# A hybrid mixer and expert layer: recurrence products re-ordered, gates one level later, routing order on ScalarE, warm-up products, split waits

### Which function is being tuned?

```python
h = rms_norm(x, norm_mix)
proj = h @ w_in
# group A: 4 heads of 64 channels, a decay recurrence over 1024 tokens
def step(state, inp):
    r_t, w_t, k_t, v_t, kk_t, b_t = inp
    sa = einsum('bhvk,bhk->bhv', state, kk_t)
    state = state * w_t[:, :, None, :] - sa[..., None] * b_t[:, :, None, :] + v_t[..., None] * k_t[:, :, None, :]
    return state, einsum('bhvk,bhk->bhv', state, r_t)
...
x = x + concat([o_a, o_b, o_c]) @ w_out        # o_b gated delta rule, o_c gated linear recurrence
h = rms_norm(x, norm_ffn)
# choose one of 4 groups, then 2 of its 8 experts, for each token; 32 experts of width 256
hid = silu(x_blk @ w_gate[e]) * (x_blk @ w_up[e])
y = hid @ w_down[e]                            # weighted by the gates and added to x
out = rms_norm(x, norm_final)
```

### Which lines change?

In the recurrence of each chunk, the product of end keys and values (`kht`, `vt`) is issued after the rhs product and no longer before the projection, and the next chunk's score product (`ak`, `vt`) after the chunk's last product. The next pass's gates on ScalarE follow the copies of level 0; squares, logarithm, root and the corresponding work of TensorE and VectorE move one level on. In routing, ScalarE copies the turned tile 1 before it squares tile 2's first half. In the experts, TensorE starts with five products whose result is not used, the up product waits for each half of the turned rows apart, and GpSimd reads the number of extra blocks ahead of its wait for the scatters.

```diff
                         heads(bank[0], 0, kr[n % 2][:, i, 0, :], st[:, i, :], start=False).then_inc(S["c1"], 1)
-                        heads(bank[2], 0, kht[:, i, :], vt[:, i, :], stop=False)
                         between(i, 0)
                         at(pe, n, "rh", i + 1)
                         heads(bank[1], 0, upd[:, i, :], rhs[:, i % 2, :]).then_inc(S["c2"], 1)
-                        if i + 1 < NCH:
-                            heads(bank[0], 0, ak[:, i + 1, 0, :], vt[:, i + 1, :], stop=False)
+                        heads(bank[2], 0, kht[:, i, :], vt[:, i, :], stop=False)
                         between(i, 1)
                         at(pe, n, "u", i + 1)
                         heads(bank[2], 0, nht[:, i, :], us[:, i, :], start=False).then_inc(S["c3"], 1)
+                        if i + 1 < NCH:
+                            heads(bank[0], 0, ak[:, i + 1, 0, :], vt[:, i + 1, :], stop=False)
...
                     def in_levels(lv):
-                        if more and lv == 1:
+                        if more and lv == 2:
                             key_sum(n + 1)
...
                         raw_out(n + 1, R_, 2)
-                        gates(n + 1)
                     for lv in range(5):
                         ...
                         if more:
                             if lv == 0:
+                                gates(n + 1)
+                            if lv == 1:
                                 key_squares(n + 1)
-                            if lv == 2:
+                            if lv == 3:
                                 key_log(n + 1)
-                            if lv == 3:
+                            if lv == 4:
                                 key_root(n + 1)
-                            if lv == 4:
                                 decays(n + 1, (0, 1))
...
-                        if more:
-                            (scan, before, to_end, key_gate, key_scaled)[lv](n + 1)
+                        if more and lv:
+                            (scan, before, to_end, key_gate)[lv - 1](n + 1)
+                        if more and lv == 4:
+                            key_scaled(n + 1)
...
                 for i in range(NT):
-                    square(i, 0)
+                    if i != 2:
+                        square(i, 0)
                     if i:
                         for b in range(2):
                             turned(i - 1, b)
+                    if i == 2:
+                        square(i, 0)
...
-            def further(eng, body, first=None):
+            def further(eng, body, first=None, until=None):
                 n = eng.value_load(self.extra[0:1, NOV:NOV + 1], min_val=0, max_val=NOV)
+                if until:
+                    until()
...
                 turns(pool, body)
-                for b in range(2):
-                    pool.wait_ge(SC[b], 16 * (E // 2))
+
+                def scattered():
+                    for b in range(2):
+                        pool.wait_ge(SC[b], 16 * (E // 2))
...
-                further(pool, over, lambda: pool.wait_ge(O["lists"], 1))
+                further(pool, over, lambda: pool.wait_ge(O["lists"], 1), scattered)
...
-            def pe_up(pe, b, w, gb, sem):
+            def pe_up(pe, b, w, gb, sem, ta, tv, n):
                 for kt in range(KT):
+                    if kt % 4 == 0:
+                        pe.wait_ge(tv if kt else ta, n)
...
             def _(pe):
+                for _ in range(5):
+                    pe.matmul(bank[7][:], self.con("ident"), self.cons[:, 0:HALF], start=True, stop=True)
                 pe.wait_ge(GA[0], 16)
                 pe_turn(pe, 0, S["turn"])
```

More of the change, by code:

```diff
@@ L2090, in _ @@
                 pe.wait_ge(WL[0], 48)
-                pe.wait_ge(S["ta"], 1)
-                pe.wait_ge(S["tv"], 1)
-                pe_up(pe, 0, 0, 0, S["gu"])
+                pe_up(pe, 0, 0, 0, S["gu"], S["ta"], S["tv"], 1)
                 pe.wait_ge(GA[1], 16)
@@ L2102, in body @@
                             pe.wait_ge(WL[(j + 1) % NR], 48 * (it + 1 + (j + 1) // NR))
-                            pe.wait_ge(S["ta"], e + 2)
-                            pe.wait_ge(S["tv"], e + 2)
-                            pe_up(pe, (j + 1) % 2, (j + 1) % NR, (j + 1) % 2, S["gu"])
+                            pe_up(pe, (j + 1) % 2, (j + 1) % NR, (j + 1) % 2, S["gu"], S["ta"], S["tv"], e + 2)
                         pe.wait_ge(S["hid"], e + 1)
@@ L2125, in over @@
                     pe.wait_ge(V["w"], 48 * b + 48)
-                    pe.wait_ge(V["ta"], b + 1)
-                    pe.wait_ge(V["tv"], b + 1)
-                    pe_up(pe, 0, 0, 0, V["gu"])
+                    pe_up(pe, 0, 0, 0, V["gu"], V["ta"], V["tv"], b + 1)
                     pe.wait_ge(V["hid"], b + 1)
```

### What does the profiler show before the change?

How to read it: one execution, slowest core, us unless ns; L and a number is a source line. 1 busy time by engine, 2 the same in 40 slices (tenths; PEclk the granted TensorE clock), 3 DMA queues, 4 the chain that set the end, 5 groups by cost and what they waited for, 6 DMA issues and landing times. The chain is left out here.

```text
span 1355.7 us, 22652 instructions
## 1 busy us (share of the span) xinstructions
PE 1234.9 (91%) x9265; PEld 729.5 (54%) x9265; DVE 550.1 (41%) x1092; ACT 377.7 (28%) x687; POOL 110.0 (8%) x164
## 2 busy tenths in 40 slices
PE   6999889898999999999999998996999999999930
PEld 4444756565777476575856754553444444444410
DVE  3227644445301375656857544442111111111118
ACT  4264424242223251624416221111111111111103
POOL 0000000000000010100101000002222222222100
PEclk9999999999999999999999998997999999999975
DMA  5200000003000201101105043006899988898527
GB/s 220 68 0 14 22 18 2 2 2 104 10 1 1 79 18 32 32 17 31 33 9 206 5 145 124 31 17 232 286 325 326 324 316 318 309 324 319 201 103 301
DMA packets 114162, 167.04 MB, mean 123 GB/s; under 512 B 11286, under 2 KB 96796, under 8 KB 108956
## 3 DMA queue, kind: packets, MB, share of 16 engines
q1 hardware_dynamic: 104860, 148.98, 31.5%
q0 software_dynamic: 9216, 16.80, 3.3%
HBM read 157.34 MB, written 25.18 MB: 135 GB/s over the span
## 5 line engine op out<-in xcount | busy, mean ns | idle before, releaser
L750 PE MATMUL bank<-hT_or_x,w_three 128*128 128x512 f32 x384 | 177.8, 599 | 4.1 <-ACT gdn_raw L653 2.1
L2072 PE MATMUL bank<-w_gate_up_early,lru_w_or_z 128*128 128x512 f32 x256 | 115.7, 606 | 1.8 <-DVE lru_w_or_z L2183 1.8
L2072 PE MATMUL bank<-mixT,lru_w_or_z 128*128 128x512 f32 x256 | 112.5, 592 | 0.0
L750 PEld LDWEIGHTS bank<-hT_or_x,w_three 128*128 128x128 f32 x384 | 68.9, 192 | 70.0 <-issue 66.4
L2146 ACT ACTIVATE lru_w_or_z<-bank 128x512 f32<-128x512 f32 x32 | 19.1, 597 | 275.2 <-PE bank L2066 275.2
L1097 PE MATMUL bank<-hT_or_x,w_three 128*128 128x512 f32 x192 | 89.9, 607 | 0.0
L2221 DVE COPY ex_hid_t<-bank 128x256 f32<-128x256 f32 x32 | 13.6, 425 | 187.7 <-PE bank L2077 187.7
L2072 PEld LDWEIGHTS bank<-w_gate_up_early,lru_w_or_z 128*128 128x128 f32 x256 | 49.6, 194 | 64.6 <-issue 64.6
L2072 PEld LDWEIGHTS bank<-mixT,lru_w_or_z 128*128 128x128 f32 x256 | 48.6, 190 | 61.2 <-issue 61.2
L1092 PE MATMUL bank<-arena 64*64 64x64 f32 x1280 | 62.5, 222 | 6.0 <-ACT arena L1401 5.3
L603 POOL TENSOR_TENSOR gdn_work<-gdn_work,cons_sb 128x512 f32<-128x512 f32 x8 | 12.8, 1622 | 647.9 <-ACT gdn_work L675 647.9
(11 more groups left out here) (395 smaller groups left out, 1912.4 us busy)
## 6 DMA issues: line engine op xcount, KB each, us to landing
w_gate_up_early<-moe_w_gate SPq DMA_DIRECT2D x16, 1024.0 KB, 5.6
w_gate_up_early<-moe_w_up SPq DMA_DIRECT2D x16, 1024.0 KB, 10.2
w_down_early<-moe_w_down SPq DMA_DIRECT2D x16, 1024.0 KB, 12.1
mixT<-moe_w_gate SPq DMA_DIRECT2D x16, 1024.0 KB, 5.7
mixT<-moe_w_up SPq DMA_DIRECT2D x16, 1024.0 KB, 10.3
ex_w_down<-moe_w_down SPq DMA_DIRECT2D x16, 1024.0 KB, 12.1
w_three<-w_in SPq DMA_DIRECT2D x18, 512.0 KB, 3.8
fin_y<-expert_rows SPq DMA_DIRECT2D x8, 1024.0 KB, 13.3
```

The source lines that it names most:

```text
L750: ins = pe.matmul(self.bank[b0 + half][:], wqkv[:, m, kt, :], self.hT[:, kt, half * HALF:(half + 1) * HALF], start=kt == 0, stop=kt == KT - 1)
L2072: ins = pe.matmul(bank[gb][:], xt[:, b, kt, :], W[w][0][:, kt, :], start=kt == 0, stop=kt == KT - 1)
```

### How long did it take before?

| | |
|---|---|
| median of three runs | 1356.2 us (1353.93 to 1357.15) |
| profiled execution: time, span | 1357.68 us, 1355.7 us |
| PE busy | 1234.9 us (91%) |
| PE waits: state update L1608; copies L1401; copies L1387 | 10.8 us (28 times); 5.3 (24); 5.1 (4) |
| PE waits: first gathered rows; routing copies L1800 | 8.0 us (once); 4.3 (twice) |
| granted PE clock, 288 to 294 us (levels of the third pass) | 0.72 of full |
| granted PE clock, 821 to 825 us (routing) | 0.50 |
| granted PE clock, 915 to 930 us; 930 to 935 us (experts' start) | 0.50; 0.55 |
| last scatter, GpSimd | starts at 1302.07 us, 0.98 us |
| first load of the final stage, SyncE | starts at 1312.51 us |

### What happened to the run time?

Run time went down by 0.79%.

The changed kernel takes 1344.51 us (median of six, 1342.93 to 1348.32), the kernel before in the same runs 1355.63 us (1353.93 to 1357.15). The ratio is 0.9921, with a 95% interval of 0.9906 to 0.9937: 10.7 us won (8.5 to 12.7) by the ratio; the medians lie 11.1 us apart. The profiled executions are 1355.7 us (before) and 1341.9 us (after) long, 13.8 us apart: the first (timed 1357.68 us) lies above the six timed ones of its kernel, the second (1343.8 us) is the third fastest of its six.

What follows compares the result with a forecast made beforehand. TensorE was taken to set the pace almost everywhere, so only its idle or slow time and the hand-over could be won. Terms of 6, 1, 3.5, 4 and 2 us sum to 16.5, 15 taken: 1341 us, 1334 to 1349.

Steps and rivals of the forecast that it cites:

- Recurrence, forecast 6 us: Recurrence chunks: moving the end-key product and the next score product into waits shortens TensorE's path, about 6 us won.
- the term of 32 chunks x 0.2 us: Recurrence: eight chunks in four passes each win the 0.21 us from 316.99 to 317.20, about 6 us.
- Gates one level later, forecast 1 us: Levels: the 1.54 us wait ends, later waits of 0.9 and 0.8 us come; mostly the third pass wins, 1 us.
- Routing, forecast 3.5 us: Routing: of TensorE's 3.61 us copy wait 2.7 us come back, 4 if the clock holds; the slot product awaits VectorE.
- Experts' start, forecast 4 us: Experts' start: warm-up products fill 8.01 us idle and raise the clock, split wait starts the first half: 4 us.
- Register read, forecast 2 us: Hand-over after the experts: GpSimd's earlier register load gives an estimated 2 us at the end.
- The strongest way to slower: ScalarE waits at levels two and four drop the clock each pass, late warm-ups delay gathers' use: 1360 us; slower 0.03.
- Late warm-up products, its other half: Experts' start: late warm-ups delay the use of the gathers; no size of its own, part of the 1360 us case.

Runs made afterwards that it cites:

- run 35: No run's label but a count: the unchanged kernel before, executed 35 times beside the four single-part kernels, 1350.44 to 1358.58 us.
- the first four experiments: The kernel before with one part each: end-key product moved, 1350.86 us; levels moved, 1353.17 us; routing order changed, 1352.72 us; warm-up products added, 1353.04 us.

### Why the time came inside the forecast range, and which terms missed

The forecast was 1341 us (1334 to 1349), faster, from a sum of 16.5 us of which 15 were taken; measured were 1344.51 us and 10.7 us won (8.5 to 12.7). Direction and range held; the gain was forecast some 4 us too large. The main cause of the gain is that TensorE, the engine that sets the pace, waits less on its chain and works less at half clock. The two profiled executions, 1355.7 and 1341.9 us long, lie 13.8 us apart. Of these about 7.4 are shorter waits: 3.3 in the recurrence's chunks, 1.05 in the levels, 1.16 in routing, 1.17 by the split waits, 0.68 by the earlier register read, less 0.44 by which the warm-up products outlast the gather, and some tenths beside. About 6.4 are granted clock: 1.55 in the third pass's levels, 2.57 in routing, 4.0 at the experts' start, less 1.70 lost in the last down product. The shorter waits came in every profiled kernel that had the edits for them. Much of the clock did not, so it is in part luck that the sum landed in its range.

By their ratios, the four parts that were run alone won 3.9 us (the end-key product), 2.0 (the levels), 2.6 (the routing order) and 2.0 (the warm-up products), each uncertain by 1.5 to 2 us either way. The split waits, the register read and the score product's move were not run alone; what is said of them is read from timelines.

- **Recurrence, forecast 6 us: the mechanism was right, the size was not.** In a chunk of the kernel before, TensorE issued the state product, then the product of end keys and values (the end-key product), then full-size products of the next pass's projection (gate products in the last pass); the rhs product had to wait for all of them although its input was ready. The step that failed is the term of 32 chunks x 0.2 us: it took the whole 0.21 us between the end-key product and the projection as won. A chunk shrank by 0.12 us (2.81 to 2.69), and the chunks gave 3.3 us. The projection now starts 0.26 to 0.27 us after the state product begins, while the end-key product had started 0.17 us after it: a small product behind another small one started sooner than a full-size one does, and that 0.10 us had been hidden in the 0.21. The Trainium skill, "TensorEngine Tiling (Array Packing)", section "Key Properties", says that changing the tiling mode drains TensorE; the 0.27 us from a product in the 64x64 mode to one in the 128x128 mode, against 0.17 within the mode, is in line with it. The weight load of the projection is also the longer one (0.19 us on average against 0.135), and no run parts the two.
- **Which product mattered.** With the end-key product moved alone the kernel took 1350.86 us (ratio 0.9971) and the middle chunks 2.69 us. The other move, of the next chunk's score product to behind the chunk's last product, only fills a wait in three passes; in the last pass, where a gate product stands in the second half of each chunk, the chunk stayed at 3.62 us with the end-key product moved alone and took 3.50 with both moves.
- **Gates one level later, forecast 1 us: right in the mechanism, low in size.** Near zero was forecast for the first two passes; they won 0.41 and 0.32 us. The 1.54 us wait became 0.79 us at the next level and 0.48 us (0.36 with the levels moved alone) at the first rhs product; forecast were 0.9 and 0.8. In all 1.05 us were won, and 1.55 us more in the profiled pair, because the old third pass fell to half clock. The forecast counted on that half clock from one execution; it came in three of five profiled executions with the old order.
- **Routing, forecast 3.5 us: the profiled pair shows 3.72, but not every profiled kernel does.** The slot product was named as the one that would wait for VectorE; it is the logits, which also wait for the selection (2.45 us). The wait gave 1.16 us and the clock 2.57. From the turn of tile 1 to that of tile 2 the kernel before took 16.20 us. With the routing order alone it was 15.74 us at half clock, 0.46 less; in the full change and in the full change without warm-up products it was 12.48 and 12.49. With the old order and three unused products in the wait it was 13.63, which shows that idleness ahead, and not the order as such, cost the clock.
- **Experts' start, forecast 4 us: 4.69 at the place, but not kept.** The 4 us are the clock's 0.93 and 3.05 us on the first turns and the first up product; the split waits came on top with 1.17, less the 0.44. The forecast had no term for the end of the stage, where the last down product took 5.40 us instead of 3.70 in the profiled changed kernel (granted clock 0.68 over it). Warm-up products alone were worth 3.8 us at the start in the trace; beside the split waits only 1.45, and the full change without them takes 1343.96 us against 1344.51. Their worth in the full change is within the measurement's uncertainty.
- **Register read, forecast 2 us: 0.68.** No row stood behind the 2 us. From the last scatter's start to the final stage's first load the kernel before took 10.44 us, and with GpSimd's read of the number of extra blocks put ahead of its wait 9.76. Much of what is left would be the scatter itself, as the scatters took 7.4 us from issue to landing in the median.
- **The strongest way to slower** had new ScalarE waits dropping the clock in each pass. The waits came, at 0.8 and 0.5 us; the clock stayed full in all nine such passes that were profiled. Late warm-up products, its other half, cost the 0.44 us.

What stays open: whether the half clock in the last down product has to do with the warm-up products or falls by chance (one of eight profiled kernels); whether the clock behind routing's shorter wait (kept in two of three kernels, one execution each) goes by chance or by kernel; and what the split waits and the register read are worth alone.

### What carries over to other kernels?

Price a re-ordered product by the start-to-start times of its neighbours in the new order, not by the gap that it leaves: a change of product shape between neighbours takes part of it back. When work on an in-order engine is moved out of the way of a wait, follow it to the next point where another engine needs that engine; here most of the 1.54 us came back as 0.79 and 0.48. Value products whose result is not used only together with the other changes at the same place, and over several executions: their 3.8 us alone shrank to 1.45 in the trace beside the split waits, and to nothing that the times show.

### What did the runs show of the hardware?

The kernel before, run 35 times beside the first four experiments, took 1350.44 to 1358.58 us, with a mean granted clock of 0.974 to 0.968 of full: the shorter executions tended to be those with the higher clock. Where the time moves so, one profiled pair (13.8 us) can overstate the typical gain (10.7).

The clock fell behind some waits and not behind others of the same length: 2.45 us in routing kept it twice and lost it once, 1.54 us in the third pass lost it in three of five executions (in the first two passes never), and the 1.11 and 0.52 us ahead of the last down product once in eight kernels. Behind the longer waits it was at half every time it was profiled: 3.61 us in routing (four kernels without a fill; in one of them it fell only behind the logits) and about 8 us at the experts' start. There the clock was down even before that wait: behind 2.2 us of waiting near the end of routing (1.87 in one kernel) two rank products took 0.61 us in all eight profiled kernels, 0.39 a few us earlier, and the granted clock was 0.51 in the kernel before. The Trainium skill, "TensorE: Matmul & The Clock Gate", section "HAM oscillation — how this bites in real kernels", tells of waits for data that put the clock back, so that the next burst starts at the lower rate; the routing rows agree where the clock fell, with 3.76 us for four products at half clock and 1.96 at full, and the two kernels that kept the clock behind 2.45 us show that such a wait need not do it.

A ScalarE table load was 1.28 us at each of the places shown, and the activation behind it began at once (load at 285.38, sigmoid at 286.67 us), so a function moved to another level takes its load along.
